# A new order of loads and products at the start of a four-layer f32 kernel, an earlier evacuation in its 5-tap convolution, and other borders between three of its phases

## What was changed

SyncE, which issues the loads: the small gains come first, then the first weight chunk in two halves and x in four quarters, each beside a chunk of weights; constants that are needed later are loaded later. The result is stored in five parts, the last two of two tiles each, instead of four parts of four tiles.

```diff
+
+            sp.dma_start(vec[:, 0:NFIRST], io["vecs"][:, 0:NFIRST]).then_inc(sem("vec_in"), 16)
+            sp.dma_start(raw[0][:, 0:CW // 2], io["w_p"][0][:, 0:CW // 2]).then_inc(sem("raw_first"), 16)
+            x_part(0)
+            sp.dma_start(raw[0][:, CW // 2:CW], io["w_p"][0][:, CW // 2:CW]).then_inc(sem("raw_in0"), 16)
+            for n in range(1, 4):
+                x_part(n)
+                pin_load(n)
+            sp.dma_start(onehot[0:33, :], io["c_onehot"][0:33, :]).then_inc(sem("onehot_in"), 16)
+            for n in range(4, 10):
+                pin_load(n)
+            sp.dma_start(ident[:, :], io["c_ident"]).then_inc(sem("consts_in"), 16)
+            sp.dma_start(corr[:, :], io["c_corr"]).then_inc(sem("consts_in"), 16)
+            for n in range(10, 16):
+                pin_load(n)
+            for n in range(4):
+                for j in range(12):
+                    load("qkv", n, j, io["w_qkv"], 6, j // 2, (j % 2) * CW, CW)
+                if n == 0:
+                    sp.dma_start(vec[:, NFIRST:NVEC], io["vecs"][:, NFIRST:NVEC]).then_inc(sem("vec_in2"), 16)
+                if n == 1:
+                    for m in range(2):
+                        sp.dma_start(poolw[m][:, :], io["w_pool"][m]).then_inc(sem("poolw_in"), 16)
+                if n == 2:
+                    sp.dma_start(tri[:, :].bitcast(F32), io["c_tri"]).then_inc(sem("mask_in"), 16)
+                    sp.dma_start(cmask[:, :], io["c_cmask"]).then_inc(sem("mask_in"), 16)
 
...
                     load("naout", i, j, io["w_naout"], 2, j // 2, (j % 2) * CW, CW)
-            for n in range(4):
-                sp.wait_ge(sem("result_ready"), 4 * (n + 1))
-                o = slice(n * 4 * SEQ, (n + 1) * 4 * SEQ)
+            for n, (lo_, hi_) in enumerate(STORES):
+                sp.wait_ge(sem("result_ready"), n + 1)
+                o = slice(lo_ * SEQ, hi_ * SEQ)
                 sp.dma_start(io["out"][:, o], result[:, o]).then_inc(sem("stored"), 16)
-            sp.wait_ge(sem("stored"), 64)
```

```diff
-            pool.wait_ge(sem("brow_ready"), HEADS)
-            G.dma_start(brows[:, :], btab[:, :]).then_inc(sem("brow_out"), 16)
+            pool.wait_ge(sem("brow_ready"), 1)
+            G.dma_start(brow[:, :], browt[0:HEADS, :]).then_inc(sem("brow_out"), 16)
             gch.mark(G.memset(p3(pa, 0, 8, 0, META), 0.0))
-            pool.wait_ge(sem("const_made"), 1)
+            pool.wait_ge(sem("brow_out"), 16)
+            G.dma_start(brows[:, :], brow.rearrange("h n -> (h n)").unsqueeze(0).to_broadcast([P, HEADS * 384])
+                        ).then_inc(sem("brows_out"), 16)
             gch.mark(G.memset(p3(pb, 2, 8, 0, META, 2), 0.0))
-            pool.wait_ge(sem("brow_out"), 16)
+            pool.wait_ge(sem("brows_out"), 16)
```

```diff
+            def gained(i, k):
+                A.activation(tok(result, k, i, 2, 0, SEQ, SEQ), tok(x, k, i, 2, META, SEQ), ACT.Identity,
+                             scale=vcol("g_final", k, i, 2)).then_inc(sem("gained"), 1)
...
+            def first_hi(j):
                 act.wait_ge(sem(f"raw_in{j}"), 16)
                 A.copy(whi[j][:, :], raw[j][:, :]).then_inc(sem("hi_done"), 1)
...
+            def scaled_hi(q):
+                act.wait_ge(sem(f"x_in{q}"), 16)
+                for n in range(4 * q, 4 * q + 4):
+                    A.activation(xh[:, n * TOK:n * TOK + TOK], x[:, n * TOK:n * TOK + TOK], ACT.Identity,
+                                 scale=vcol("g_attn", n)).then_inc(sem("xh_ready"), 1)
+
+            def squares(q):
+                m = 4 * (q % 2) * TOK
+                A.activation(xsq[q // 2][:, m:m + 4 * TOK], x[:, 4 * q * TOK:4 * (q + 1) * TOK],
+                             ACT.Square).then_inc(sem("sq_done"), 4)
+
+            act.wait_ge(sem("raw_first"), 16)
+            A.copy(whi[0][:, 0:CW // 2], raw[0][:, 0:CW // 2]).then_inc(sem("hi_first"), 1)
+            act.wait_ge(sem("vec_in"), 16)
+            scaled_hi(0)
+            act.wait_ge(sem("raw_in0"), 16)
+            A.copy(whi[0][:, CW // 2:CW], raw[0][:, CW // 2:CW]).then_inc(sem("hi_done"), 1)
+            for q in range(1, 4):
+                scaled_hi(q)
+                first_hi(q)
+            split("pin", 0, 1)
+            squares(0)
+            squares(1)
+            split("pin", 0, 2)
+            squares(2)
+            squares(3)
+            split("pin", 0, 3)
+            split("pin", 1, 0)
+            split("pin", 1, 1)
             norm(0)
             ch.end()
...
                 glu(i, True)
+            split("outa", 0, 0)
             evacuated("glu", 7, 5)
             gate(pez, zt[:, :], ACT.Sigmoid, "ezb_ready")
             table(EXP_LN)
 
 
+            for c in range(1, 4):
+                split("outa", 0, c)
             norm(3)
             ch.end()
```

```diff
+            def pin_product(j, n, kts, done=True):
+                product("pin", j // 4, j % 4, n % 2, xh, xl, kts, TOK, META, SEQ, kts[0] == 0, kts[-1] == 15,
+                        pin_bank[n], done)
+
+            pe.wait_ge(sem("lo_first"), 1)
+            for kt in range(8):
+                pe.wait_ge(sem("xs_ready"), kt + 1)
+                if kt < 4:
+                    wh, wl = whi[0][:, kt * P:kt * P + P], wlo[0][:, kt * P:kt * P + P]
+                    o = kt * TOK + META
+                    T.matmul(bank[0][:, 0:SEQ], wh, xh[:, o:o + SEQ], start=kt == 0, stop=False)
+                    T.matmul(bank[0][:, 0:SEQ], wh, xl[:, o:o + SEQ], start=False, stop=False)
+                    T.matmul(bank[0][:, 0:SEQ], wl, xh[:, o:o + SEQ], start=False, stop=False)
+                else:
+                    pin_product(0, 0, (kt,), kt == 7)
+            pin_product(1, 1, range(8))
+            for j in (2, 3):
+                for kt in range(8, 16):
+                    pe.wait_ge(sem("xs_ready"), kt + 1)
+                    pin_product(j, j - 2, (kt,), kt == 15)
+            pe.wait_ge(sem("onehot_in"), 16)
+            o_ = VECS["rel"][0]
+            T.matmul(bank[6][0:HEADS, 0:384], vec[0:33, o_:o_ + HEADS], onehot[0:33, :], start=True,
+                     stop=True).then_inc(sem("brow_done"), 1)
+            for n in range(2, 8):
+                if n == 4:
+                    pe.wait_ge(sem("acc_done"), 2 + 16)
+                    norm(0)
+                if n >= 6:
+                    pe.wait_ge(sem("bank_free"), n - 3)
+                for j in (2 * n, 2 * n + 1):
+                    pin_product(j, n, ktiles(j))
+            pe.wait_ge(sem("consts_in"), 16 * 2)
 
...
-                        bank[2] if n_tile == 2 else None, done)
+                        {2: bank[2], 3: bank[3]}.get(n_tile), done)
 
...
             for n in range(3):
                 projecting(3 + n, n, (15,), stop=True)
-            pe.wait_ge(sem("bank_free"), tile("naout", 1, 1) + 1)
             projecting(6, 3, range(8), start=True)
             projecting(7, 3, range(8, 16), stop=True)
             for j in range(4):
                 if j % 2 == 0:
-                    pe.wait_ge(sem("bank_free"), tile("naout", 2, j // 2) + (0, 1)[j // 2])
+                    pe.wait_ge(sem("bank_free"), tile("naout", 2, j // 2) - 1)
                 product("naout", 2, j, j // 2, oh, ol, ktiles(j), SEQ, 0, SEQ, j % 2 == 0, j % 2 == 1)
```

```diff
+            V.memset(ones[:, :], 1.0).then_inc(sem("ones_ready"), 1)
+
+            def first_lo(j):
+                dve.wait_ge(sem("hi_done"), j + 1)
+                V.tensor_tensor(wlo[j][:, :], raw[j][:, :], whi[j][:, :].bitcast(F32),
+                                SUB).then_inc(sem("lo_done"), 1)
+
+            def scaled_lo(lo_, hi_):
+                for n in range(lo_, hi_):
+                    o = slice(n * TOK, n * TOK + TOK)
+                    dve.wait_ge(sem("xh_ready"), n + 1)
+                    V.scalar_tensor_tensor(out=xl[:, o], in0=x[:, o], scalar=vcol("g_attn", n),
+                                           in1=xh[:, o].bitcast(F32), op0=MUL,
+                                           op1=SUB).then_inc(sem("xs_ready"), 1)
+
+            def pin(n):
+                wait_chunk_done(dve, "pin", n // 2, (2, 3)[n] if n < 2 else n % 2 * 2 + 1)
+                freed("pin", n // 2, n % 2, V.tensor_tensor(
+                    praw[:, n * TOK + META:n * TOK + TOK], pin_bank[n][:, 0:SEQ], rs[0][:, META:TOK], MUL))
+
+            dve.wait_ge(sem("hi_first"), 1)
+            V.tensor_tensor(wlo[0][:, 0:CW // 2], raw[0][:, 0:CW // 2], whi[0][:, 0:CW // 2].bitcast(F32),
+                            SUB).then_inc(sem("lo_first"), 1)
...
+            dve.wait_ge(sem("x_in0"), 16)
+            scaled_lo(0, 4)
+            dve.wait_ge(sem("hi_done"), 1)
+            V.tensor_tensor(wlo[0][:, CW // 2:CW], raw[0][:, CW // 2:CW], whi[0][:, CW // 2:CW].bitcast(F32),
+                            SUB).then_inc(sem("lo_done"), 1)
+            for q in range(1, 4):
+                dve.wait_ge(sem(f"x_in{q}"), 16)
+                scaled_lo(4 * q, 4 * q + 4)
+                first_lo(q)
```

(134 more changed lines are left out.)

## What the kernel has to compute

```python
h = rms_norm(x, attn_norm_g[l])
proj = h @ w_in[l]
q, k, v, p = jnp.split(proj, [ATTN_WIDTH, 2 * ATTN_WIDTH, 3 * ATTN_WIDTH], axis=-1)
a = moba_attention(rms_norm(heads(q), q_norm_g[l]), rms_norm(heads(k), k_norm_g[l]), heads(v), rel_bias)
m = multiscale_pool(p, pool_w[l], pool_scale[l])
x = x + jnp.concatenate([a, m], axis=-1) @ w_out[l]
...
xbc = jax.nn.silu(depthwise_conv(jnp.concatenate([xs, Bm, Cm], axis=-1), conv_w, conv_b))
...
h = h + jnp.einsum("ble,ed->bld", o, w_out)
h = rmsnorm(h, final_norm_g)
return h[:, N_META:]
```

## The kernel as it stood

| | before |
|---|---|
| median of 3 runs | 2548.99 us (2548.77 to 2549.07) |
| the profiled execution: its time / its span | 2548.33 us / 2546.5 us |
| TensorE busy | 2470.7 us, 97% of the span |
| VectorE busy | 1845.9 us, 72% |
| ScalarE busy | 1159.9 us, 46% |
| GpSimd busy | 595.4 us, 23% |
| DMA, mean over the span | 173 GB/s |

### Its profile

One profiled execution on the slowest core, in us unless ns is written; L12 is line 12 of the kernel. 1 busy time (PEld: TensorE's weight loads), 2 busy tenths in 40 slices (PEclk: granted clock), 3 DMA queues, 4 the chain that ended last, 5 costly groups with the idle time before them and its releaser, 6 DMA issues.

```text
span 2546.5 us, 54292 instructions
## 1 busy us (share of the span) xinstructions
PE 2470.7 (97%) x18686; PEld 2348.4 (92%) x18686; DVE 1845.9 (72%) x3319; ACT 1159.9 (46%) x1643; POOL 595.4 (23%) x347
## 2 busy tenths in 40 slices
PE   6999999999999999999999999999999999999997
PEld 6999899999999888899987799999899999999976
DVE  5777877777777655577789978888772567666656
ACT  4344444444444444444456543333443444444442
POOL 0400000000000000002037747777777201001100
PEclk9999999999999999999999999999999999999999
DMA  7554655555555666656554545556455655555543
GB/s 262 158 157 143 187 183 189 183 188 182 182 189 186 203 189 188 194 169 199 174 168 139 154 133 173 173 173 189 149 164 172 186 161 164 171 158 164 165 141 128
DMA packets 158750, 441.28 MB, mean 173 GB/s; under 512 B 39248, under 2 KB 53968, under 8 KB 158304
## 3 DMA queue, kind: packets, MB, share of 16 engines
q1 hardware_dynamic: 155536, 428.34, 54.7%
q0 software_dynamic: 3152, 12.13, 1.6%
HBM read 436.67 MB, written 11.08 MB: 176 GB/s over the span
## 4 chain that ended last, share of the span: by engine, by line
PE 67%; DVE 11%; POOL 10%; issue 7%; ACT 3%; DVEq 1%; DMA 0%; ACTq 0%; POOLq 0%; SPq 0%
PE bank L965 15%; PE bank L967 15%; PE bank L966 15%; PE bank L960 11%; POOL wlo L520 10%; PE bank L961 6%; DVE wlo L1350 4%; DVE c L1722 2%; PE bank L1267 1%; DVE eb L1813 1%; ACT c L747 1%; PE bank L1248 1%; ACT whi L564 1%; DVE pad L1361 0%; PE bank L963 0%
## 5 line engine op out<-in xcount | busy, mean ns | idle before, releaser
L965 PE MATMUL bank<-xhl,whi 128*128 128x256 f32 (+1 forms) x4496 | 1294.0, 288 | 26.0 <-DVE wlo L1420 20.3
L966 PE MATMUL bank<-xhl,whi 128*128 128x256 f32 (+1 forms) x4496 | 1284.0, 286 | 0.0
L967 PE MATMUL bank<-xhl,wlo 128*128 128x256 f32 (+1 forms) x4496 | 1283.3, 285 | 0.0
L564 ACT CAST whi<-raw 128x1024 fp32r<-128x1024 f32 x785 | 809.5, 1044 | 626.9 <-PE bank L967 501.3
L1350 DVE TENSOR_TENSOR wlo<-raw,whi 128x1024 fp32r<-128x1024 f32 x625 | 764.1, 1236 | 210.2 <-ACT whi L564 205.6
L965 PEld LDWEIGHTS bank<-xhl,whi 128*128 128x128 f32 x4496 | 852.2, 190 | 40.2 <-issue 30.1
L967 PEld LDWEIGHTS bank<-xhl,wlo 128*128 128x128 f32 x4496 | 852.1, 190 | 0.0
L966 PEld LDWEIGHTS bank<-xhl,whi 128*128 128x128 f32 x4496 | 849.4, 189 | 0.9 <-issue 0.2
L520 POOL TENSOR_TENSOR wlo<-raw,whi 128x1024 fp32r<-128x1024 f32 x160 | 384.0, 2409 | 137.6 <-ACT whi L564 137.6
L960 PE MATMUL bank<-fhl,whi 128*128 128x512 f32 x928 | 329.2, 398 | 0.0
L961 PE MATMUL bank<-fhl,wlo 128*128 128x256 f32 x960 | 264.4, 281 | 0.0
(11 more groups left out here) (286 smaller groups left out, 2565.3 us busy)
## 6 DMA issues: line engine op xcount, KB each, us to landing
raw<-w_up SPq DMA_DIRECT2D x176, 512.0 KB, 4.3
raw<-w_na SPq DMA_DIRECT2D x128, 512.0 KB, 3.8
raw<-w_glu SPq DMA_DIRECT2D x96, 512.0 KB, 3.7
raw<-w_down SPq DMA_DIRECT2D x80, 512.0 KB, 4.0
raw<-w_xbc SPq DMA_DIRECT2D x64, 512.0 KB, 4.4
raw<-w_qkv SPq DMA_DIRECT2D x48, 512.0 KB, 3.8
raw<-w_mix SPq DMA_DIRECT2D x32, 512.0 KB, 4.2
raw<-w_za SPq DMA_DIRECT2D x32, 512.0 KB, 3.9
```

The lines of the kernel that those rows point to most:

```text
L564: A.copy(whi[s][:, :], raw[s][:, :]).then_inc(sem("hi_done"), 1)
L965: T.matmul(out, wh, mh[:, o:o + n], start=head, stop=False)
L966: T.matmul(out, wh, ml[:, o:o + n], start=False, stop=False)
L967: ins = T.matmul(out, wl, mh[:, o:o + n], start=False, stop=last)
```

## Timing with the edit

New time over old: 0.9846, so faster.

The changed kernel takes 2510.51 us (median of 4, 2508.5 to 2511.59) against 2549.03 us before (2548.77 to 2550.83): 38.5 us less, a ratio of 0.9846 with a 95% interval of 0.9829 to 0.9864. The profiled execution took 2508.5 us with a span of 2506.7 us.

What follows compares the result with a forecast made beforehand. TensorE, busy 97% of the span, was taken as the bound. Gains of 17 us (beginning), 5 (glu to outa), 4.5 (naout), 2.5 (end) and at most 1 (5-tap order) sum to 30 us, so 2519 us, range 2510 to 2528.

Steps and rivals of the forecast that it cites:

- the border from glu to outa: Between glu and outa: most of TensorE's 6.2 us wait for GpSimd's low part and its smaller followers go, 5 us gained.
- the 5-tap order: 5-tap convolution in xbc: reordering moves work on VectorE while TensorE is nearly always busy, 1 us gained at most.
- The beginning: Kernel start up to the fifth chunk: 19 us gained from earlier products and fewer bias matmuls, less 2 us, leaving 17 us.
- The start of the fifth chunk: Kernel start: fifth chunk begins near 23 us instead of 42.2, after loads ending near 16 us, rounding, subtracting and one chunk.
- The first product: Kernel start: TensorE's first product needs about a third of the bytes, so it comes near 6 us instead of 18.4.
- the norm between the chunks: Kernel start: VectorE does the norm's factor between eighth and ninth chunk, two evacuations and the ninth's subtraction; 2 us taken off.
- The two runs of eight bias matmuls: Kernel start before the change: two runs of 2.77 us each, one chunk of about 3.0 us between; they shrink to one matmul.
- naout: In naout: the 3.8 us wait goes with the new bank, perhaps with a little slow clock behind it, 4.5 us gained.
- The end: Kernel end: sixteen products of 0.40 us become five wide ones and the last store is half as large, 2.5 us gained.
- GpSimd's sums: Beside the first head's norm: GpSimd's sums still lie there, so no gain was counted.
- The way to slower: Remaining twelve input chunks each arrive 3 us late, 36 us against 30, giving 2555 us; chance of slower 0.02.

## Looking back

### Why the time came out lower than predicted

The kernel went from 2549.03 to 2510.51 us, ratio 0.9846 (0.9829 to 0.9864). Two causes together made half of the gain, and the prediction sized both too small.

**The main miss: the border from glu to outa, forecast 5 us, measured 12.0.** That TensorE's waits there would go was right; the size of the term was off. ScalarE executes in the order of its program; in the kernel before it stood 4.2 us for the last gate of glu and 7.4 us for the norm behind it, both of which wait for VectorE, so GpSimd had no rounded chunk to subtract for 12.7 us, and TensorE had no low part. From the waits before (who waited for whom: us in total, times, longest):

```profile
POOL wlo L520 <- ACT whi L564: 15.2, 5, 12.7
ACT nt L578 <- DVE nv L1391: 7.4, 1, 7.4
...
ACT bank L583 <- DVE zt L1361: 4.2, 1, 4.2
```

TensorE's waits for GpSimd are 6.2 us at the border and 0.8 and 1.6 us later in outa, 8.6 us in one row of its list. The forecast of 5 us, for most of the first and for the other two, is less than the first alone. Left out, too, was what follows on the stop of 6.2 us: 6.8 us at half clock (0.66 in the mean of 10 us), the first 1.6 of them still in the stop, so that 2.6 us more were lost. With the early splits alone taken back, outa was 8.95 us longer, with a stop of 6.2 us and 6.8 us of half clock again; 6.2 and 2.6 make 8.8. With the old order of the swish activations alone, outa was 3.3 us longer, with the two later waits again, 2.4 us together. The two runs make 12.3 us, against the 12.0 measured.

**The second miss: the 5-tap order (VectorE empties the bank before it subtracts the next chunk), forecast at most 1 us because TensorE "is nearly always busy" there, measured 7.1.** That is so for most of xbc, but not for its start. Two windows of the kernel before (us; busy us and instruction count of PE, PEld, DVE, ACT, POOL; granted clock; DMA share, GB/s) and VectorE's wait up to 1200 us:

```profile
1100.00:1150.00 50.00, 45.90 (x346) 45.02 (x346) 41.45 (x77) 22.98 (x31) 0.00 (x0) 0.97 0.49 157
...
1200.00:1250.00 50.00, 50.00 (x398) 50.00 (x398) 38.72 (x58) 23.59 (x33) 0.00 (x0) 1.00 0.51 168
```

```profile
DVE c L1722 <- ACT c L747: 13.8, 15, 1.0
```

VectorE set the pace in the first part of xbc's 32 convolutions: 6.58 us for one with the old order alone put back, of which 0.91 us were spent waiting for ScalarE's first tap, against 6.06 us that TensorE needs. With the new order one takes 5.70 us. By the roundings, 6.8 of the 7.1 us were gained in the first 14 convolutions. With the old order put back, xbc was 198.54 us again instead of 191.42. It was so without the 3.4 us of half clock that the kernel before had in that stretch (from 1112.6 us), which fits a pace that TensorE does not set. The busy time also understates the loss: in 20 us at the start of xbc the old order has 145 recorded matmuls and the new one 161, 10% apart, and the busy time, 18.7 and 20.0 us, only 6%.

**The beginning: forecast 17 us, measured 13 to 15.** The start of the fifth chunk, forecast "near 23 us", came at 23.25, but on another path, so the number is in part luck. The forecast had the last of the loads, its rounding and subtraction and then one chunk on the path. In the trace the path goes from the second quarter of x, which landed at 9.70 us, to TensorE at 10.90 us and stays with TensorE, whose products took 0.21 us each up to 13.8 us and 0.12 us after. The first product was at 7.8 us, not 6, since the first quarter of x landed at 6.45 us: half a chunk and a quarter of x are half the bytes of a chunk and half of x, not the third that was forecast. The step that was mis-sized is the norm between the chunks, for which 2 us were taken off: the chunk that had to wait for it was the tenth, not the ninth, TensorE stood 2.6 us for it and ran 3.4 us at half clock behind it, 4.3 us in all. With that chunk's parts made ahead of the norm the beginning was 3.5 us shorter; with the old beginning and everything else new the kernel took 2524.87 us, 14.4 us more (12.8 by the two ratios to the kernel before, 0.9896 and 0.9846). The two runs of eight bias matmuls that the forecast names are runs of eight records, two for each of four matmuls; their times, and so the sum, are not touched by it.

**naout: forecast 4.5 us, measured 3.6.** The new bank removed the wait of 3.8 us and the half clock behind it; three waits of 0.6 to 0.9 us for VectorE came in its place. This was read from the two traces; no run undid it alone.

**The end: forecast 2.5 us, measured 1.5** by the traces. The products gave 1.7 us (6.4 against 4.7). The last store, half as large, gave nothing: from the end of the last product to its landing it is 3.2 us after and 2.6 before.

**GpSimd's sums: forecast nothing, and the trace agrees.** They still run beside the first head's norm, and TensorE's wait for that head is 3.4 us after and 3.5 us before.

**The way to slower**, later input chunks each arriving 3 us late, did not come about: one of the twelve did, by 2.6 us.

By the two traces, the two misses add 13.1 us to the forecast of 30, the beginning, naout and the end take 5.8 off, and 2.5 us were gained in stretches for which nothing was forecast (0.5 from qkv to dt, 1.9 in ssd and glu, 0.1 in outb and na): 39.8 us, by which the spans differ.

Of these, the 1.9 us in ssd and glu are at least in part the clock: 1.5 of them lie in glu, at whose entry the kernel before had 3.4 us at half clock (from 1484.6 us) and the changed one had none. Most of the difference between executions of one kernel (2508.5 to 2511.6 us here) seems to be such stretches, but only the profiled ones show where they lay.

### What to carry to other kernels

Price a wait of the bounding engine together with what can follow it: here a stop of 6.2 us cost another 2.6 us by the half clock, a stop of 2.6 us another 1.7, and a stop of 3.4 us at the entry of glu between nothing and another 2.5. Where the bounding engine is called busy, look at every stretch of the phase, and count its instructions per microsecond against a stretch that surely runs at full pace. The chain of waits does not decide it here: before, it names VectorE's lines in nearly all of xbc, also from 1200 us on, where both kernels take 6.06 us for two chunks. An engine that executes in order should have the work that others wait for ahead of any instruction that may itself wait.

### What was not expected of the hardware

The granted clock had only two values in all traces, 0.5 and 1.0 of full speed, and the recorded stretches of 0.5 were 3.4 or 6.8 us long, and longer only at the very end. But for those at the end, all except one began during a stop of TensorE of 1.8 to 6.2 us or within 1.5 us behind one; the exception, at 36.7 us with the old beginning, came behind four bias matmuls with 33 rows each (33.7 to 36.6 us). The Trainium skill, page "TensorE: Matmul & The Clock Gate", section "Part 1: The HAM clock gate (the "warmup" mystery)", states that the gate knows two ratios and follows how busy TensorE has been; the two values and the stops agree. What was new is that the same stop does not always get such a stretch. The one at the entry of glu, 3.4 us long in every trace, was followed by none in the changed kernel, by 3.4 us in the kernel before and by 6.8 us with the splits of outa put back; the one at the entry of xbc, 1.9 us, by none in the changed kernel and by 3.4 us with the swish order undone.

While GpSimd's sums run, VectorE's steps of 128 x 512 with two inputs in SBUF took 0.7 or 1.7 us each, as they happened to lie. The Trainium skill, page "SBUF — State Buffer", section "Who interferes with whom", states that such an instruction contends with a GpSimd instruction that reads SBUF, and that the one that comes later is blocked. In the changed kernel the step of 1.79 us begins at 83.55 us and ends at 85.34, and a sum of GpSimd that began at 82.47 ends at 84.79, 0.55 us before it, which agrees. With the tenth chunk ahead of the norm, the next step takes 1.66 us, from 81.99 to 83.65 us, and the sum that began at 81.37 ends at 83.10, again 0.55 us before it.
